# Filler matmuls in four layer-norm gaps and before the experts, a held bias addition, and an earlier cast of weights

## The edit

Four things are done.

- `keep_busy(count)` issues `count` fp32 matmuls of the identity with 512 columns of constants into a bank that nobody reads. It is called at the end of each layer norm's sums (5 of them, 4 at "ln1_1"), and 6 are called between the index products and the first transposes of the expert part.
- `norm_bias` waits once for all eight low parts, where it waited for each tile's own. In two of its three calls such a wait already stood ahead of it; the third is "ln1_0".
- `norm_hi` casts the second weight item of the next stage in two halves, behind its third and its fifth cast of x.
- `ahead` leaves out the cast of that item at its old place, behind all eight casts of x.

```diff
+            def keep_busy(count):
+
+                for _ in range(count):
+                    nc.tensor.matmul(ps[:, 7], ident, consts[:, 0:S], start=True, stop=True)
+
             def norm_end(name, n):
...
                 pe.wait_ge(n_sq, LN_SQUARES * (i + 1))
                 nc.tensor.matmul(ps[:, 6], consts[:, LESS_D:LESS_D + P], mean_square, start=False, stop=True).then_inc(n_stat, 1)
+                keep_busy(4 if name == "ln1_1" else 5)
...
             index(0)
+            keep_busy(6)
             turn_x(0, 0)
             turn_x(0, 1)
...
             def norm_bias(name):
 
+                pool.wait_ge(x_lo, split_base[name] + KD)
                 for c in range(KD):
-                    pool.wait_ge(x_lo, split_base[name] + c + 1)
                     nc.gpsimd.tensor_scalar(xT[:, c], xT[:, c], vec(LN_AFFINE[name][1])[:, c:c + 1], None, ALU.add).then_inc(n_bias, 1)
...
+        AFTER_NORM = {"ln_in": "in1", "ln1_0": "ffn3_up0", "ln2_0": "in2"}
...
         def ahead(split, n, slot, half, size, j, count):
...
+            if split is act_split and isinstance(n, int) and n in [first[stage] for stage in AFTER_NORM.values()]:
+                return
             split(n + 1, 1 - slot, half + slot, size)
...
                         nc.scalar.activation(xh[:, k], xT[:, k], ACT.Identity, bias=b[:, k:k + 1]).then_inc(x_hi, 1)
+                        if k in (2, 4):
+                            n = first[AFTER_NORM[name]] + 1
+                            cols = slice((k // 2 - 1) * (ITEM // 2), (k // 2) * (ITEM // 2))
+                            act.wait_ge(raw_loaded[n % 2], (n // 2 + 1) * 16)
+                            act.wait_ge(item_done, n - 1)
+                            ins = nc.scalar.copy(wh[:, n % 2, cols], raw[:, n % 2, cols])
+                            if k == 4:
+                                ins.then_inc(hi_ready, 1)
```

More of the change, by code:

```diff
@@ L1448, in pool_moe, with pe_moe @@
                 pool.sem_inc(e_stored, 1)
-        def pe_moe(pe):
+        def pe_moe(pe, keep_busy):
             pe.wait_ge(tables3, 16)
@@ L2509, in _ @@
             mixed_columns(2, "ln1_1")
-            pe_moe(pe)
+            pe_moe(pe, keep_busy)
 def up_layout(w1, w3):
```

## The computation

```python
def layer_norm(x, g, b):
    xf = x.astype(jnp.float32)
    mu = jnp.mean(xf, -1, keepdims=True)
    var = jnp.mean(jnp.square(xf - mu), -1, keepdims=True)
    return ((xf - mu) * lax.rsqrt(var + LN_EPS) * g + b).astype(x.dtype)

def second_block(x, ...):
    h = layer_norm(x, ln_in_g, ln_in_b)                  # "ln_in"
    for l in range(2):
        m = hybrid_mixer(h, ...)                         # begins with h @ w_in
        h = layer_norm(ALPHA * h + m, ln1_g[l], ln1_b[l])  # "ln1_0", "ln1_1"
        if l % 2 == 0:
            f = swiglu(h, ...)
        else:
            f = moe_swiglu(h, moe_router, ...)           # 8 experts, top 2
        h = layer_norm(ALPHA * h + f, ln2_g[l], ln2_b[l])  # "ln2_0"
    return h
```

## The kernel as it stood

| what | value |
|---|---|
| median of 3 runs | 2612.38 us (2609.87 to 2614.29) |
| profiled execution | 2614.66 us, span 2612.8 us |
| TensorE busy | 2481.7 us, 95% |
| VectorE busy | 1395.0 us, 53% |
| ScalarE busy | 1031.2 us, 39% |
| GpSimd busy | 195.5 us, 7% |
| chain that ended last | PE 83%, DVE 8%, ACT 3%, DMA 3%, issue 2% |

### Profiler output for the unedited kernel

One profiled execution on the slowest core, in us unless ns is written; L12 is line 12 of the kernel. 1 busy time (PEld: TensorE's weight loads), 2 busy tenths in 40 slices (PEclk: granted clock), 3 DMA queues, 4 the chain that ended last, 5 costly groups with the idle time before them and its releaser, 6 DMA issues.

```text
span 2612.8 us, 37945 instructions
## 1 busy us (share of the span) xinstructions
PE 2481.7 (95%) x15190; PEld 2010.3 (77%) x15190; DVE 1395.0 (53%) x2043; ACT 1031.2 (39%) x1402; POOL 195.5 (7%) x136
## 2 busy tenths in 40 slices
PE   8999999998999999989999999999997999999993
PEld 6888888776788887867768888777775888888882
DVE  5433446465543344566453323457655666667666
ACT  4222233334422222346432212234543555655652
POOL 1000010000100002200130000220011000000000
PEclk9999999999999999999999999999997999999997
DMA  4222223111322221320112322222113677777773
GB/s 152 104 105 81 108 87 111 65 33 33 113 104 105 81 109 69 112 94 33 65 66 98 112 81 102 89 92 97 49 39 155 254 276 255 268 269 283 271 269 137
DMA packets 50750, 328.34 MB, mean 126 GB/s; under 512 B 5856, under 2 KB 5984, under 8 KB 19168
## 3 DMA queue, kind: packets, MB, share of 16 engines
q1 hardware_dynamic: 45184, 310.60, 32.6%
q0 software_dynamic: 4032, 13.88, 1.6%
q10 hardware_dynamic: 1440, 2.57, 0.3%
HBM read 317.58 MB, written 9.44 MB: 125 GB/s over the span
## 4 chain that ended last, share of the span: by engine, by line
PE 83%; DVE 8%; ACT 3%; DMA 3%; issue 2%; POOL 0%; DVEq 0%; ACTq 0%; POOLq 0%; SPq 0%
PE ps L2335 17%; PE ps L2336 16%; PE ps L2337 16%; PE ps L924 4%; PE ps L1543 2%; PE ps L1527 2%; PE ps L1544 2%; PE ps L1545 2%; DMA expert_rows<-y_tail,sidx 2%; PE ps L1582 2%; PE ps L423 1%; PE ps L1569 1%; PE ps L1583 1%; PE ps L1584 1%; PE ps L979 1%
## 5 line engine op out<-in xcount | busy, mean ns | idle before, releaser
L2335 PE MATMUL ps<-xh,wh 128*128 128x512 f32 x1280 | 503.6, 393 | 29.9 <-DVE xl L2188 14.0
L2336 PE MATMUL ps<-xl,wh 128*128 128x512 f32 x1280 | 501.2, 392 | 0.0
L2337 PE MATMUL ps<-xh,wl 128*128 128x512 f32 x1280 | 500.8, 391 | 0.0
L1914 DVE TENSOR_TENSOR wl<-raw,wh 128x2048 fp32r<-128x2048 f32 (+3 forms) x137 | 330.7, 2414 | 155.9 <-ACT wh L1909 155.8
L1909 ACT CAST wh<-raw 128x2048 fp32r<-128x2048 f32 (+3 forms) x137 | 270.2, 1972 | 347.3 <-PE ps L2337 307.8
L1770 DVE TENSOR_TENSOR wml<-raw_m,wmh 128x2048 fp32r<-128x2048 f32 (+1 forms) x146 | 307.2, 2113 | 164.0 <-ACT wmh L1629 162.6
L1629 ACT CAST wmh<-raw_m 128x2048 fp32r<-128x2048 f32 (+1 forms) x146 | 258.7, 1772 | 190.4 <-PE ps L1527 117.2
L2335 PEld LDWEIGHTS ps<-xh,wh 128*128 128x128 f32 x1280 | 242.3, 189 | 86.3 <-issue 19.3
L2337 PEld LDWEIGHTS ps<-xh,wl 128*128 128x128 f32 x1280 | 242.2, 189 | 50.9
L2336 PEld LDWEIGHTS ps<-xl,wh 128*128 128x128 f32 x1280 | 242.4, 189 | 50.5 <-issue 0.5
L2335 PE MATMUL ps<-ah,wh 128*128 128x512 f32 x528 | 206.2, 391 | 0.0
(11 more groups left out here) (385 smaller groups left out, 4021.2 us busy)
## 6 DMA issues: line engine op xcount, KB each, us to landing
raw_m<-in_moe SPq DMA_DIRECT2D x104, 1024.0 KB, 5.5
raw<-in_ffn_up SPq DMA_DIRECT2D x65, 1024.0 KB, 4.8
raw_m<-in_moe SPq DMA_DIRECT2D x32, 768.0 KB, 4.5
raw<-in_in SPq DMA_DIRECT2D x20, 1024.0 KB, 4.8
raw<-in_ffn_down SPq DMA_DIRECT2D x12, 1536.0 KB, 6.6
raw<-in_ffn_down SPq DMA_DIRECT2D x12, 1280.0 KB, 5.4
raw<-in_cmp SPq DMA_DIRECT2D x8, 1024.0 KB, 4.8
raw<-in_out SPq DMA_DIRECT2D x8, 1024.0 KB, 4.9
```

The lines of the kernel that those rows point to most:

```text
L1914: nc.vector.tensor_tensor(wl[:, slot, 0:size], raw[:, slot, 0:size], wh[:, slot, 0:size].bitcast(F32), ALU.subtract).then_inc(lo_ready, 1)
L2335: nc.tensor.matmul(dst, hi_w, hi_x, start=(k == 0), stop=False)
L2336: nc.tensor.matmul(dst, hi_w, lo_x, start=False, stop=False)
L2337: return nc.tensor.matmul(dst, lo_w, hi_x, start=False, stop=(k == last_k))
```

## Measured

The kernel needs nearly the same time, 0.26% less.

The kernel takes 2605.47 us (median of 16 runs, beside 2612.55 us for the kernel before in the same runs): a ratio of 0.9974, 95% interval 0.9967 to 0.9981, or 7.1 us less. The profiled execution took 2606.57 us, its span 2604.7 us. One of the 16 runs of the kernel after took 3153.98 us at a mean granted clock of 0.747 (0.985 to 0.989 in the others), and the ratio leaves it out.

The account below looks back on a forecast made before the run. TensorE was taken to bound these stages; gains of 2.3, 2.2, 3.1 and 0.3 us at the norms and 2.5 us before the experts, together about 10 us, gave 2602.5 us, range 2597.5 to 2608 us.

Parts of the forecast that it names:

- The three norms before large products: At "ln_in", "ln2_0" and "ln1_0": clock held and second item ready earlier, 2.3, 2.2 and 3.1 us less.
- The clock is held: At the norms: five fp32 fillers take 4.3 us, end within the 4.68 us idle, and the clock stays at 1.00.
- Two norms before a mixer: Behind "ln_in" about twelve slow matmuls at 0.2 us extra are saved, 2.3 us; behind "ln2_0" likewise 2.2 us.
- The norm before the dense SwiGLU: Behind "ln1_0": second item, held by its weights, starts near 1338.5 instead of 1341.63, 3.1 us gained.
- The norm before the router: At "ln1_1": the router waits for ScalarE's tiles anyway, so only 0.3 us gained.
- the six fillers before the experts: Before the experts: fillers end 1.5 us after the gather; faster transposes and products bring 2.5 us less, 0 to 3.
- No later wait takes it back: After the norms and experts: all gains lie on the chain and none is lost later, together about 10 us.
- The feared other way: Norms and experts: fp32 fillers fail to hold the clock, six last 10.2 us, time 2615.6 us; no separate chance given.

## Looking back

### Why the prediction came out right, and the step that failed

The time was forecast as 2602.5 us, between 2597.5 and 2608 us, and 2605.47 us was measured. The three norms before large products were forecast to bring 7.6 us and brought 7.6 us in the traces; the 3 us by which the forecast was too good lie in two later steps, named below. The main cause was the forecast one: TensorE's clock no longer falls in the gaps of the layer norms, and the second weight item is ready when the first ends. The granted clock in the 4 us behind the first norm's gap is 1.00 where it was 0.50, and with the fillers at the norms taken out the kernel takes 2609.8 us: 4.3 of the 7.1 us are theirs, in the presence of the rest. In the traces the three norms bring 7.6 us with these fillers and 1.4 us without. The other two parts let the faster clock be used: with the cast put back, or the bias additions not held, the kernel takes 2608.64 us either way.

- **The clock is held.** The forecast was that five fp32 matmuls, 4.3 us long, end before the first low part and keep the clock at 2.4 GHz. They lasted 4.45 us by their modelled ends, left 0.39 us of idle, and the clock stayed at 1.00 behind all three norms. The page TensorE: Matmul & The Clock Gate of the Trainium skill, section "What's actually happening", says that the engine is throttled by default and that activity releases it, at one of two rates. The traces agree: the fillers' results are read by nobody, and their presence alone sets which of the two clocks the first products behind the norm get.
- **Two norms before a mixer: 2.3 and 2.2 us forecast, 2.2 and 2.1 us measured.** The clock alone is not enough there: with the cast left at its old place, TensorE waited 0.92 and 0.91 us for the second item's low parts, and 1.1 and 0.9 us were gained.
- **The norm before the dense SwiGLU: 3.1 us forecast, 3.3 us measured.** All three parts are needed: without the fillers 1.1 us, without the held bias 0.9 us, without the earlier cast 2.1 us, with the fillers alone nothing. GpSimd's addition ran beside VectorE's scaling of x and stretched it from 0.743 us to between 1.10 and 1.18 us where the bias was not held. The GPSIMD Engine Reference of the Trainium skill, section "Key points", says that the two engines share their SBUF interfaces and contend where a VectorE instruction has two inputs there. The trace agrees for the scaling and not for the low part of x: with two such inputs too, it kept its median of 0.742 us beside the same additions, and there the measurement stands.
- **The norm before the router: 0.3 us forecast, 0.2 us measured.** The tiles from ScalarE set its pace at either clock. That the fillers bring the 0.2 us is not shown: with the norms' fillers taken out the router's sixteen products took 5.59 us just as with them (5.81 us in the kernel before), and the same 0.2 us was gained.
- **The step that failed: the six fillers before the experts, 2.5 us forecast, 0.0 us measured.** Two things in it were off. They lasted 8.2 us and not 7.3 us, as their pieces stayed 0.85 us apart for 6 us, until 2007.8, where 4 to 5 us had been assumed; the stretches from 2000 to 2008 show a clock of 0.50 and 0.54. So the transposes came 2.5 us late and not 1.5 us. And the clock that they won was lost again. Stretches of the kernel after, with busy us and instructions of TensorE, its weight loads, VectorE, ScalarE and GpSimd, then the granted clock, the DMA share and GB/s:

```profile
2000.00:2004.00 4.00, 4.00 (x12) 2.87 (x13) 1.87 (x12) 0.00 (x0) 1.35 (x2) 0.50 0.00 0
2004.00:2008.00 4.00, 4.00 (x6) 1.54 (x5) 3.86 (x7) 0.00 (x0) 0.57 (x1) 0.54 0.53 164
2008.00:2012.00 4.00, 3.56 (x21) 2.07 (x19) 2.25 (x2) 0.99 (x2) 0.00 (x0) 1.00 0.00 0
2012.00:2016.00 4.00, 2.95 (x10) 2.42 (x11) 0.84 (x2) 3.65 (x4) 0.00 (x0) 0.82 0.02 4
2016.00:2020.00 4.00, 4.00 (x15) 3.18 (x14) 2.15 (x1) 0.00 (x0) 0.00 (x0) 0.76 0.00 0
```

The chain of work that ended last, in order of time, in the same stretch (start, us):

```profile
2001.86 8.22 PE ps L2365 x12
2010.08 0.88 PE ps L1496 x8
...
2014.24 0.23 PE ps L1545
2014.47 0.27 PE ps L1546
2014.74 0.43 PE ps L1544
```

The fillers themselves stand on the chain for 8.22 us. After the small transposes TensorE waits 1.49 us for the first expert's high and low parts, until 2013.05, and six products later its products are 0.43 us apart again, eight of them, where the kernel without these fillers has 13. Whether the wait, the small transposes ahead of it or both let the clock fall was not tried; a wait of that length did not do it by itself in the second mixer of the same run, where TensorE idled 1.65 us ahead of 1768.91 and the granted clock stayed at 1.00. With the six fillers taken out the kernel takes 2605.68 us instead of 2605.47 us.

- **"No later wait takes it back" was wrong by 0.9 us.** In the second mixer a weight item landed later against its request: 5.94 us from the issue to the cast (1763.28 to 1769.22), where it had been 4.85 us (1770.79 to 1775.64). Five of five traced kernels with fillers at the norms took 5.8 to 6.6 us for it, the two without 4.7 and 4.9 us. Why is open; no run tells it apart, and each kernel has one trace.
- The feared other way, that fp32 fillers do not hold the clock, did not occur at any norm.

Together: 7.6 us at the norms, 0.2 at the router, 0.0 at the experts, less 0.9 in the mixer, is 6.9 us against 7.1 us in the medians. The two profiled spans differ by 8.1 us; the loop over the experts adds the rest there, and single executions of either kernel spread by over 5 us.

### What to carry to other kernels

Where TensorE must idle a few microseconds ahead of dense work, matmuls into an unused bank, fitted to end before the work can start, can keep the clock, as they did at three norms here; check then what the faster engine needs next, for here the weights of the second item decided whether the clock was worth 1 or 2 us. Fillers that start when the clock is already low run at half speed, so they can outlast the wait that they fill, and the clock that they win can be lost again right behind, as it was before the experts: count both before placing them. Small work on a neighbouring engine that is needed only much later can be worth holding until a critical chain has passed: holding the bias additions here was worth 3.2 us of the kernel's time (2608.64 us without it, 2605.47 us with it).

### What was not expected of the hardware

- GpSimd's addition stretched only one of two VectorE operations with the same kinds of operands: the scaling of x from 0.743 us to between 1.10 and 1.18 us, the low part of x not at all (medians of 0.743 us with the bias held and 0.742 us beside the additions). Which operand makes the difference was not tried.
- The number of slow products behind the same gap of TensorE (4.67 and 4.68 us of idle) was not fixed: without the norms' fillers the stretch behind "ln_in" shows clocks of 0.61 and 0.54, the one behind "ln2_0" 0.63 and 0.94, with 14 and 6 slow products. The page TensorE: Matmul & The Clock Gate of the Trainium skill, section "What's actually happening", says that the count of slow matmuls of one kernel varies from run to run; here it varied between two like gaps of one run.
